# Second FFN on eight cores: each output product two input products behind, not one, and the first turns one weight unit later

**Trace summary.** The page is one execution under the profiler, slowest core; times in us unless marked ns, Lnnn a source line. Parts: engine busy times, 40 slices in busy tenths (PEclk is TensorE's granted clock), DMA queues, the critical chain, the costliest instruction groups (busy, mean ns, idle before and its releaser), DMA issues.

```text
span 683.9 us, 11056 instructions; the slowest of 8 cores (680.0 to 683.9 us)
## 1 busy us (share of the span) xinstructions
PE 662.1 (97%) x3506; PEld 551.3 (81%) x3506; DVE 470.7 (69%) x651; ACT 354.7 (52%) x512; POOL 87.1 (13%) x60
## 2 busy tenths in 40 slices
PE   8999999999999999999999999999999998999995
PEld 6988878889988878887677988889977797788773
DVE  4852567777452678775986687777677557998874
ACT  4542566546232655645444455554346573867760
POOL 0016600000126500001000000000004660000000
PEclk9999999999999999999999999999999999999998
DMA  7853299747302512247559698966732778899960
GB/s 236 271 208 131 93 247 100 186 123 225 116 31 93 165 53 77 80 152 251 165 160 290 193 262 255 330 209 198 218 115 93 246 236 291 251 301 353 313 224 31
DMA packets 43864, 129.50 MB, mean 189 GB/s; under 512 B 8848, under 2 KB 13520, under 8 KB 43808
## 3 DMA queue, kind: packets, MB, share of 16 engines
q1 hardware_dynamic: 41504, 124.57, 57.2%
q10 hardware_dynamic: 2304, 4.22, 4.2%
HBM read 124.44 MB, written 4.33 MB: 188 GB/s over the span
## 4 chain that ended last, share of the span: by engine, by line
PE 74%; DVE 7%; ACT 5%; SPq 4%; issue 4%; DMA 4%; DVEq 0%; ACTq 0%; POOL 0%; POOLq 0%
PE bank L661 11%; PE bank L663 11%; PE bank L662 11%; PE bank L1580 9%; PE bank L746 5%; SPq L597 4%; PE bank L1581 4%; PE bank L1683 3%; PE bank L1684 3%; PE bank L1685 3%; DMA out_raw<-in_weights 3%; PE bank L747 2%; DVE WL L632 2%; PE bank L894 2%; PE bank L781 2%
## 5 line engine op out<-in xcount | busy, mean ns | idle before, releaser
L632 DVE TENSOR_TENSOR WL<-raw,WH 128x1024 fp32r<-128x1024 f32 x151 | 185.9, 1270 | 46.0 <-ACT WH L623 45.5
L623 ACT ACTIVATE WH<-raw 128x1024 fp32r<-128x1024 f32 x160 | 161.1, 1052 | 31.1 <-DMA raw<-in_weights 22.7
L661 PE MATMUL bank<-WH,XRH 128*128 128x512 f32 x224 | 89.8, 401 | 0.0
L662 PE MATMUL bank<-WL,XRH 128*128 128x512 f32 x224 | 88.4, 395 | 0.0
L663 PE MATMUL bank<-WH,XRL 128*128 128x512 f32 x224 | 88.4, 395 | 0.0
L1580 PE MATMUL bank<-XB,WH 128*128 128x416 f32 x288 | 87.1, 367 | 0.0
L632 DVE TENSOR_TENSOR XRL<-raw,XRH 128x1024 fp32r<-128x1024 f32 x28 | 39.1, 1402 | 57.1 <-ACT XRH L623 57.1
L661 PE MATMUL bank<-WH,XB 128*128 128x512 f32 (+1 forms) x184 | 74.1, 403 | 2.6 <-DVE XB L1550 2.0
L1581 PE MATMUL bank<-XB,WL 128*128 128x208 f32 x288 | 74.1, 257 | 0.0
L663 PE MATMUL bank<-WH,XB 128*128 128x512 f32 (+1 forms) x184 | 72.5, 394 | 0.0
L662 PE MATMUL bank<-WL,XB 128*128 128x512 f32 (+1 forms) x184 | 72.4, 393 | 0.0
(11 more groups left out here) (229 smaller groups left out, 1143.0 us busy)
## 6 DMA issues: line engine op xcount, KB each, us to landing
raw<-in_weights SPq DMA_DIRECT2D x160, 512.0 KB, 8.2
raw<-in_hist SPq DMA_DIRECT2D x28, 512.0 KB, 5.9
bias_raw<-in_weights SPq DMA_DIRECT2D x14, 512.0 KB, 17.3
out_raw<-in_weights SPq DMA_DIRECT2D x8, 512.0 KB, 16.0
bias_scratch<-AO ACTq DMA_DIRECT2D x1, 3712.0 KB, 44.1
R<-in_weights SPq DMA_DIRECT2D x5, 512.0 KB, 12.4
side_raw<-in_weights SPq DMA_DIRECT2D x5, 512.0 KB, 14.0
gainB<-in_ln_gain SPq DMA_DIRECT2D x4, 512.0 KB, 6.4
```

The source lines that it names most:

```text
L623: nc.scalar.activation(hi, raw_of(u), ACT.Copy).then_inc(hi_done, 1)
L632: nc.vector.tensor_tensor(lo, raw_of(u), hi.bitcast(F32), ALU.subtract)\
L661: nc.tensor.matmul(to, sh, wh, start=one, stop=False)
L662: nc.tensor.matmul(to, sh, wl, start=False, stop=False)
```

**Timings so far.**

| what | value |
|---|---|
| time, median of 3 runs (lowest, highest) | 685.83 us (684.8, 692.28) |
| profiled execution: its own time | 685.46 us |
| its span, slowest core (5) | 683.9 us |
| spans of the eight cores | 680.0 to 683.9 us |
| granted TensorE clock, core 5 | 0.995 |
| busy share of the span: PE, DVE, ACT, POOL | 97%, 69%, 52%, 13% |
| second FFN's products | 576.1 to about 676 us of the span |
| DMA engines' share 600 to 608, 608 to 616, 616 to 648, 648 to 664 us | 1.00, 0.96, 1.00, 0.77 |
| DVE busy in 616 to 632, 632 to 648, 648 to 664 us | 14.48, 13.12, 13.88 of 16 us |

**Computes.**

```python
D_MODEL = 1024
D_FF = 2816

def swiglu(x, w_in, w_out):
    gate, up = jnp.split(x @ w_in, 2, axis=-1)
    return (jax.nn.silu(gate) * up) @ w_out

    h = layer_norm(ALPHA * h + mix, ln_gain[layer, 0], ln_bias[layer, 0])
    h = layer_norm(ALPHA * h + swiglu(h, w_ffn_in[layer], w_ffn_out[layer]),
                   ln_gain[layer, 1], ln_bias[layer, 1])
```

**Modification.** The output product of step s now follows the input product of step s + 2 (before: s + 1). Layer 0 keeps its order. The turn of step s stays in the input product of step s + 1, but in the second and third step of layer 1 it stands after the third weight unit of that product, no longer after the second. The last turn, which stood inside the output product of step 9, now stands between the output products of steps 8 and 9. The unit order, the slots and the split lists follow from the new order of products.

```diff
+LAG = [1, 2]
@@ def ffn(layer)
         for s, (j, t) in enumerate(steps):
             panel(("in", layer, j, t), [("in", layer, j, k) for k in range(4)])
-            if s > 0:
-                jo, to = steps[s - 1]
+            if s >= LAG[layer]:
+                jo, to = steps[s - LAG[layer]]
                 panel(("out", layer, jo, to), [("out", layer, jo, k) for k in range(2)])
         if layer == 1:
-            panel(("out", layer, *steps[-1]), [("out", layer, FG - 1, k) for k in range(2)])
+            for jo, to in steps[-LAG[1]:]:
+                panel(("out", layer, jo, to), [("out", layer, jo, k) for k in range(2)])
             return
@@ def ffn_tensor
-                product(pe, ("in", layer, j, t), XH[t], XL[t], n, bank[s % 2][0:n, :], between={2: lambda: middle(s)})
-                if s > 0:
+                product(pe, ("in", layer, j, t), XH[t], XL[t], n, bank[s % 2][0:n, :], between={3 if layer == 1 and s < 3 else 2: lambda: middle(s)})
+                if s >= LAG[layer]:
 
                     between = None
-                    if layer == 1 and s == len(steps) - 1:
-                        between = lambda: turn(s)
                     if layer == 0 and s == 1:
 
                         between = lambda: norm_tensor(pe, norm, 1, ACC[1])
-                    out(s - 1, between)
+                    out(s - LAG[layer], between)
             last = len(steps) - 1
             if layer == 1:
+                turn(last)
+                out(last - 1)
                 out(last)
                 return
```

**Estimate beforehand.** Weights set the second FFN's pace, with ScalarE waiting for nearly every unit; the 2.9 us gain goes to HB waits, and products end 0.55 us later less 0.3 us for the last turn, +0.3 us: 686.1 us, 683.6 to 688.6.

**Outcome.** Change in run time: +1.1%.

The changed kernel takes 694.75 us (median; 694.38 to 695.47) against 687.17 us for the kernel before in the same comparison: ratio 1.0108, 95% interval 1.0082 to 1.0134. It is slower by about 1.1%. Three of the 12 executions of the kernel before took 692.28 to 692.53 us; the clocks of their cores are not on record.

A forecast was written before the change was run, and what follows sets the result against it.

The forecast's parts named there:

- The step that failed: Second FFN: an output product is 12 matmuls of 0.23 us, 2.8 us, so each turn wants its HB 2.8 us earlier.
- The rival that the prediction named for the slower side: Two more units kept in the 15 slots delay splits and loads, 0.9 us in eight steps: 693 us; slower by over 1% 0.05.
- The part on waits: Second FFN: the 2.9 us gain is handed to waits for HB; products end 0.55 us later, less 0.3 us: +0.3 us.
- Waits for HWL gone: Second FFN: the output product no longer waits for HWL, at most 2.9 us in four waits.
- Second turn: At 594.51 us: the turn gets one unit back, comes 1.4 us earlier, and its 0.39 us wait grows to about 1.8 us.
- Late steps: HB ready at 646.82, turned at 647.87: 1.05 us slack against 2.8 us gives a new wait near 1.7 us.

**Why the prediction was wrong.**

The prediction said 686.1 us (683.6 to 688.6), no change to speak of: a wait for HWL (the low part of the turned product) of at most 2.9 us goes, and waits for HB (gate times up, which the turn transposes) take its place. Measured were 694.75 us, against 687.17 us for the kernel before.

**Main cause: the granted TensorE clock falls from 1.00 to 0.81 in the second FFN and stays there.** Within the changed kernel's own executions, 80 of 96 cores read 0.965 to 0.970 on average and take 692.0 us (median), the 16 others read 0.989 or more and take 682.85 us: 9.2 us between cores that run the same program. The trace gives the size in another way. In the profiled execution matmuls start 0.231 us apart before the fall and 0.262 us after it; about 355 of the FFN's 396 matmuls come after 586 us, so the fall adds 355 x 0.031 = 11 us. The other 2 us fit what a slower TensorE saves in waits: core 4, at 0.81, waits 2.0 us for HB, the two cores of the same execution at 1.00 wait 2.8 and 5.0 us.

**That the clock is the cause, and not a companion, is shown by taking it away.** On one chip the two kernels repeated the first result, 694.69 against 687.35 us (ratio 1.0110), and each of the four executions of the changed kernel had at least one fallen pair of cores. The changed kernel with the weights of this stage set to zero, with all its instructions, loads and waits, kept 0.989 or more on 80 of 80 cores there and took 687.98 us (ratio 1.0012). On another chip, where the real weights hardly brought the fall, the changed kernel took 688.96 against 688.19 us (ratio 1.0022), and with zero weights in both kernels it was 689.04 against 687.95 us.

**The step that failed.** The sum gave every product its duration at a clock of 1.00: an output product is "12 matmuls of 0.23 us", 2.8 us. After the fall the 0.262 us from start to start make it 3.1 us, and so with every product that follows; this loss had no term in the sum. The rows behind it were read at that clock, and nothing asked whether TensorE would keep it in the new order. The rival that the prediction named for the slower side was also another one (split weights held longer in their slots, and through them the loads held up, 693 us). No wait of TensorE for a weight shows in the changed kernel: on its slowest core DMA is at 1.00 in 616 to 648 us and TensorE is busy in all of it. That 693 us is near the measured time is chance.

**Which part of the change does it.** The later first turns alone do not: without the lag they took 686.55 us (ratio 0.9989) on the chip where the whole change took 694.69 us, with 80 of 80 cores at 0.99 or more. So on that chip the lag of two is needed for it. Elsewhere the lag makes it more frequent and is not its only way: on a chip whose cores fall easily, kernels without the lag fall too, the one with the later turns alone at about 587 us, close to where the changed kernel does. There four of the cores are at 0.81 from 565 to 567 us on, before this FFN starts, in every trace. Of the other four a mean clock of 0.985 or more was kept by 2 of 28 with the lag alone and 8 of 40 with the lag and the first turn put back, against 26 of 56 in the kernel before and 8 of 20 with the later turns alone. The lag alone was not run on a chip on which the kernel before keeps its clock, so whether it is enough by itself there stays open.

**What stays open.** In the changed kernel's first comparison, and on the chip that repeated it, the fall is seen at 584.5 to 588 us. Up to there the changed kernel and the one with the later turns alone give TensorE the same instructions: two input products with the first turn in the second. What already differs is the weights that are being loaded and split at that time, those of the third input product where the other kernel has those of the first output product. Zero weights show that the values which go through the matmuls matter; how the lag reaches the clock before its first moved product was not found. Nor is the place fixed: on another chip, where the changed kernel lost the clock in one of eight executions, two cores fell only at about 601 us, right behind the first output product.

**The part on waits held in kind and was short in size.** The forecast was +0.3 us. With zero weights in both kernels and the clock up on all cores the change costs 1.1 us by the medians (689.04 against 687.95 us); their intervals against the kernel before overlap (1.0011, 0.9999 to 1.0024, and 0.9998, 0.9985 to 1.0010), so the traces carry the account of the terms:

- Waits for HWL gone: yes, none is left on any core. They were 0.7 to 2.9 us before, depending on the core, so 2.9 us was the gain of the core with the most to gain.
- Second turn (the transposes of the second step's HB): forecast to wait 1.8 us for HB, measured 2.75 us. The missing 0.95 us is on VectorE. The first turn comes 1.4 us later as well, so the split of its result does, and VectorE, which before had worked without a pause from 584 to 600 us, now stands still for it. In the changed kernel with zero weights:

```profile
586.90 0.42 DVE L1803 TENSOR_TENSOR HWL<-bank,HWH 128x256 fp32r<-128x256 f32 x1 [0.82 <-ACT HWH L1760]
```

  That this is the missing part is shown by the kernel with the lag and the first turn put back. Its second HB starts 9.75 us after its first, as in the kernel before (593.95 and 584.20 us); in the changed kernel it is 10.85 us at a clock of 0.81 and 10.66 us at 1.00. HB on core 4 of the kernel with the first turn put back, whose clock is at 0.81 by then:

```profile
584.03 0.42 DVE L1845 TENSOR_TENSOR HB<-bank,G 128x256 f32<-128x256 f32 x1
...
593.78 0.42 DVE L1845 TENSOR_TENSOR HB<-bank,G 128x256 f32<-128x256 f32 x1
```

  The prediction counted what the later turn gives TensorE and left out what it takes from the engine that feeds the next turn. The kernel with the later turns alone pays for it in another place, a wait of 2.1 us for HWL.
- A second price of that wait was left out. After 2.75 us without a matmul the clock of six of the eight cores of the changed kernel with zero weights drops for a short time, to about 0.5, which is 1.2 GHz. Core 7 of that execution, at 592 to 598 us:

```profile
592.00:594.00 2.00, 0.00 (x0) 0.00 (x0) 2.00 (x2) 0.75 (x1) 0.00 (x0) 1.00 0.90 336
594.00:596.00 2.00, 1.38 (x5) 1.22 (x6) 2.00 (x4) 0.62 (x2) 0.00 (x0) 0.52 0.85 305
596.00:598.00 2.00, 2.00 (x7) 1.63 (x6) 2.00 (x3) 2.00 (x3) 0.00 (x0) 0.63 1.02 391
```

  From this turn to the next, core 7 takes 8.48 us (594.62 to 603.10); core 6, whose clock stays at 1.00 through the same wait, takes 7.59 us (594.76 to 602.35), of which 0.20 us are a wait. That makes 1.1 us. The Trainium skill, page "TensorE: Matmul & The Clock Gate", section "What's actually happening", has the gate pass either half or all of the clock, by how busy TensorE has been; the reading of 0.52 behind a stretch without matmuls agrees, and that core 6 does not fall shows that it need not follow each time.
- Late steps: forecast was a new wait near 1.7 us where transfers pace the splits. Measured were 0.97 and 1.63 us at the turns at 647.23 and 657.60 us on core 7 of the changed kernel with zero weights; core 4 of that execution had no late wait. HB stays where the transfers put it, and one output product fewer ahead of the turn does not move it; that the transfers hold it is argued, and no run here separates it.

**What to carry to other kernels.**

Ask of every change that packs TensorE's work closer, or only reorders it: at which clock will it run? Where the clock of some cores is cut now and then already (2 of 128 cores of the kernel before, on the chip where the change lost 8 of 24), a new order that is neutral by its waits (1.1 us here) can cost 1% by the clock, and the busy share does not show it. Read the clock of every core first, compare cores of equal clock, and set the weights to zero with the same instructions to separate the cost of an order from the cost of its clock. A later turn is not free room either: it delays the work that the next engine does for the turn after it.

**What the runs showed of the hardware.**

- The granted clock has a third reading, 0.81, beside 1.00 and 0.50. In the traces it comes while TensorE is busy (where it came at 601 us TensorE had worked since 596.8 us, behind a wait of 2.75 us) and stays to the end of the products, with a dip to about 0.5 on some cores. Matmuls of 512 columns then start 0.262 us apart in place of 0.231 us: 13% more time for 19% less clock.
- It falls on pairs of cores: 0 with 1, 2 with 3, 4 with 5, 6 with 7. In none of the 160 executions with clocks on record did one core of a pair keep a mean of 0.985 and the other lose it. In the profiled execution of the changed kernel cores 4 and 5 were at 0.81 and cores 6 and 7 of the same die at 1.00. The Trainium skill, page "TensorE: Matmul & The Clock Gate", section "Seeing it yourself", has a peak-current limiter that takes a whole die to 13/16 of the clock (81%) once three of its cores run dense matmuls. The reading of 0.81 agrees with it; the pairs here do not agree with "the whole die", and the measurement decides.
- It depends on what is multiplied: on the same chip and with the same instructions 8 of 24 cores lost the clock with the real weights and 0 of 80 with zero weights. The same section has all-zero operands never trip the limiter, which agrees; here the weights were zero and the inputs of the input products were not.
- It depends on the chip. The kernel before kept its clock on 26 of 112 cores (693.7 us) on one chip and on 126 of 128 and 168 of 168 on two others (687.4 and 688.2 us).
